# A hybrid attention and convolution encoder layer on eight cores: row scales of the last group in PSUM, FFN input with the core's own tokens in even columns, the last two queries of four heads in one step, and edge masks added by VectorE

## The chip, the cores and the metric

The kernel runs on all 8 NeuronCores of one Trainium2 chip. Each core has TensorE (matrix products, result in PSUM), VectorE, ScalarE and GpSimd for element work, and SyncE, which here only issues transfers. The cores don't talk to each other. The metric is the device time of one execution in microseconds, as the slowest core has it. Lower is better.

## What is computed

One encoder layer over x of 2 x 4096 tokens with 2048 features:

```python
h = rms_norm(x, attn_norm_w)
q, k, v, gate_b, gate_c, u = split(h @ w_in)          # 1024, 256, 256, 1024, 1024, 1024
attn = banded_attention(q, k, v, sinks)               # 8 heads, 2 of k and v, |t - s| <= 128,
                                                      # ALiBi penalty, a sink logit per head
conv = gate_b * dwconv3(gate_c * u, mix_conv_w, mix_conv_b)
x = x + concat(rms_norm(attn), rms_norm(conv)) @ w_out
h = rms_norm(x, ffn_norm_w)
g = dwconv3(h @ w_gate, ffn_conv_w, ffn_conv_b)       # 5632 features
x = x + (silu(g) * (h @ w_up)) @ w_down
return rms_norm(x, final_norm_w)
```

## The kernel before

Each core computes 1024 tokens. It also needs a neighbour on either side for the convolution of the FFN, so 1026 queries (NQ), and 129 tokens on either side for keys (EXT, 1282). Tokens that lie outside the sequence must be masked. Features are on partitions, tokens in columns. Everything lives in one SBUF tensor, so the traces name every SBUF tile "arena" and every PSUM tile "ps"; the line tells what it is.

The order on each engine is written out by hand, with semaphores between them.

- **Start.** x streams in 32 pieces from SyncE's queue, w_kv and a small mask table (kmask) from GpSimd's. k and v are computed (L482, L493).
- **Projection and attention** (x from 0 to 95 in `pe_program`). `seg(x)` is 16 products of a third of the columns (342 or 343) with one 128-feature block of w_in (L517), in bank x % 4. From x = 8 on, attention step n = x - 8 stands in front of it: `scores(n)` (L535, with a product of one row, L539, that adds the mask where a block touches an edge), `turn(n - 3)` (three transposes, L549) and `mix_values(n - 4)` (L564). There are nine steps per head: eight blocks of 128 queries (i = 1 to 8) and one of two queries (i = 9), so 72. Blocks i = 1, 2, 8, 9 have the mask product.
- **The other engines per step.** VectorE: the block's evacuation (`seg_out`), `score_min`, which adds the bias table (L969) and takes the minimum (L973), and the reciprocal of the step before (L981). ScalarE: the copies of what was turned (L790) and of the attention output (L796, L798), and the exp (L781). GpSimd: the multiply by the reciprocal (L412).
- **Convolution** beside it, from x = 24 on, in periods of nine x. In phases 6, 7 and 8 of a period ScalarE makes the middle tap (L804) and VectorE the first tap (L996), the last tap (L1001), a row scale (L1006) and three blocks' evacuations at once (L955); in phase 0 ScalarE writes the output (L810, L811).
- **Output projection** (L576, three banks in turn), with `norm_mix` (L1010) ahead of it, then for each of 16 feature blocks the residual sum (L1063), a square and h2T, the FFN input (L861).
- **FFN.** 44 chunks: `gate(c)` 48 products of 342 columns in three banks (L640), `up(c)` 32 products of 512 columns in two banks (L660), which read h2T from column 1 on. `chunk(c)` on VectorE and ScalarE (L1079 to L1093) convolves, applies silu and multiplies. After each 11 chunks follow 352 down products (L680).
- **Last group.** `last_down` (L715) runs over four parts of 512, 256, 128 and 128 tokens, in units of 512 columns: 16, 8, 4, 4 units. Behind each unit VectorE adds it to x (L1120), ScalarE squares (L901), GpSimd sums the squares (L460). Then TensorE sums over features (L692), ScalarE makes the row scale by Ln and Exp (L886, L888) in an SBUF tile, and VectorE scales the 16 feature blocks (L1107) in the gaps of the next part, and of the last part at the very end. SyncE stores each four blocks. The part sums of part p are issued behind the second unit of part p + 1.

## Time and profile before

| | |
|---|---|
| median of 3 runs | 1414.26 us (1411.98 to 1414.66) |
| profiled execution | 1412.47 us, span of the slowest core 1411.4 us |
| spans of the eight cores | 1408.7 to 1411.4 us |
| TensorE busy | 1370.8 us, 97% of the span, 8508 products |
| VectorE, ScalarE, GpSimd busy | 46%, 25%, 16% |
| VectorE busy, 105 to 200 and 200 to 300 us | 57.22 of 95 and 66.96 of 100 us |
| transfers in the first two fortieths of the span | 214 and 205 GB/s |
| GpSimd's multiply, L412 | 72 times, 1371 ns on average |

The times in a profile are those of one execution. Ends of products are modelled: the distance from one start to the next is what a product takes of TensorE, and its own duration is longer by a fixed delay. A busy TensorE here means that products follow one another.

### The profile page before, as it was taken

To read this page: it belongs to the slowest core of one execution; us is meant where nothing else is said; L and a number is where in the kernel's file an instruction comes from. 1 tells how busy PE (TensorE), PEld (TensorE's weight loads), DVE (VectorE), ACT (ScalarE), POOL (GpSimd) and SP (SyncE) were. 2 spreads that over 40 slices of the span, in tenths; PEclk is the share of its full clock that TensorE was granted. 3 is DMA by queue.
4 is the path that set the end of the run, shared out by engine and by line. 5 is a ranking of instruction groups with operands and counts; after the bars stand their busy time and mean duration, and the time that the engine had idled before them with its cause. 6 is when DMAs were issued, how large, how long until landed. Compare 5 with 4: busy or idle time off the path is not lost.

```text
span 1411.4 us, 22046 instructions; the slowest of 8 cores (1408.7 to 1411.4 us)
## 1 busy us (share of the span) xinstructions
PE 1370.8 (97%) x8508; PEld 798.5 (57%) x8508; DVE 650.5 (46%) x946; ACT 351.9 (25%) x656; POOL 218.8 (16%) x267
## 2 busy tenths in 40 slices
PE   5999999999999999999999999999999999999995
PEld 3666666666666555554455554445555445555475
DVE  4665666655533444443234444234444323444366
ACT  4645566643222311110011110001111001111231
POOL 1134555530010000000000000000000000100332
PEclk9999999999999999999999999999999999999997
DMA  9993333345972844453555443537544354951023
GB/s 214 205 155 57 59 61 61 61 60 94 255 119 44 127 75 75 75 75 56 83 82 85 76 74 54 82 55 117 75 75 75 56 83 73 164 80 16 1 88 153
DMA packets 34502, 126.15 MB, mean 89 GB/s; under 512 B 3936, under 2 KB 4064, under 8 KB 32352
## 3 DMA queue, kind: packets, MB, share of 16 engines
q0 software_dynamic: 23360, 97.30, 45.0%
q1 hardware_dynamic: 11040, 27.44, 5.9%
q8 instruction: 70, 1.15, 0.3%
q14 instruction: 32, 0.26, 0.1%
HBM read 213.63 MB, written 8.39 MB: 157 GB/s over the span
## 4 chain that ended last, share of the span: by engine, by line
PE 91%; DVE 3%; DMA 2%; issue 2%; ACT 2%; POOL 0%; SPq 0%; ACTq 0%; DVEq 0%; POOLq 0%
PE ps L640 22%; PE ps L660 21%; PE ps L680 16%; PE ps L517 14%; PE ps L576 8%; PE ps L715 3%; DMA arena<-xA 2%; DVE arena L1107 1%; PE ps L549 1%; PE ps L564 1%; PE ps L535 1%; PE ps L493 1%; PE ps L482 1%; PE ps L570 0%; DVE arena L1120 0%
## 5 line engine op out<-in xcount | busy, mean ns | idle before, releaser
L640 PE MATMUL ps<-arena 128*128 128x342 bf16 x2112 | 317.3, 308 | 0.0
L660 PE MATMUL ps<-arena 128*128 128x512 bf16 x1408 | 315.5, 380 | 0.0
L640 PEld LDWEIGHTS ps<-arena 128*128 128x128 bf16 x2112 | 205.9, 98 | 110.4
L517 PE MATMUL ps<-arena 128*128 128x342 bf16 (+1 forms) x1536 | 236.9, 309 | 0.1
L660 PEld LDWEIGHTS ps<-arena 128*128 128x128 bf16 x1408 | 137.9, 98 | 164.4 <-issue 0.2
L680 PE MATMUL ps<-arena 128*128 128x512 bf16 x1056 | 228.4, 379 | 0.0
L875 ACT ACTIVATE arena<-arena 128x1024 f32<-128x1024 f32 x44 | 54.6, 1241 | 607.1 <-DVE arena L1079 607.1
L517 PEld LDWEIGHTS ps<-arena 128*128 128x128 bf16 x1536 | 145.5, 97 | 68.4 <-issue 0.4
L680 PEld LDWEIGHTS ps<-arena 128*128 128x128 bf16 x1056 | 103.4, 98 | 124.6
L1079 DVE TENSOR_TENSOR arena<-ps,arena 128x1026 f32<-128x1026 f32 x44 | 54.0, 1227 | 207.9 <-PE ps L640 207.8
L1102 DVE TENSOR_TENSOR arena<-ps,arena 128x512 f32<-128x512 f32 x96 | 66.5, 692 | 156.5 <-PE ps L680 156.4
L576 PE MATMUL ps<-arena 128*128 128x342 bf16 x768 | 113.9, 308 | 2.0 <-DVE arena L1063 1.0
L412 POOL TENSOR_SCALAR arena<-arena 128x384 bf16<-128x384 f32 (+1 forms) x72 | 98.7, 1371 | 99.7 <-DVE arena L981 97.1
L576 PEld LDWEIGHTS ps<-arena 128*128 128x128 bf16 x768 | 74.2, 97 | 41.6 <-issue 4.3
L1082 DVE SCALAR_TENSOR_TENSOR arena<-arena 128x1024 f32<-128x1024 f32 x44 | 56.7, 1288 | 63.6 <-ACT arena L875 63.6
L1088 DVE TENSOR_TENSOR arena<-arena 128x1024 f32<-128x1024 f32 x44 | 54.0, 1226 | 57.0 <-ACT arena L878 57.0
L715 PE MATMUL ps<-arena 128*128 128x128 bf16 (+2 forms) x704 | 79.3, 277 | 0.6 <-DVE arena L1093 0.6
L878 ACT ACTIVATE arena<-arena 128x1024 f32<-128x1024 f32 x44 | 46.5, 1058 | 124.5 <-DVE arena L1085 124.5
L391 POOL DMA_DIRECT2D arena<-w_gate x44 | 23.3, 529 | 322.3 <-PE ps L640 314.8
L715 PEld LDWEIGHTS ps<-arena 128*128 128x128 bf16 x704 | 55.9, 100 | 24.5 <-issue 1.6
L391 POOL DMA_DIRECT2D arena<-w_up x44 | 23.3, 530 | 266.4 <-PE ps L660 266.4
L1085 DVE SCALAR_TENSOR_TENSOR arena<-arena 128x1024 f32<-128x1024 f32 x44 | 56.6, 1285 | 4.6
(96 smaller groups left out, 972.3 us busy)
## 6 DMA issues: line engine op xcount, KB each, us to landing
arena<-w_gate POOLq DMA_DIRECT2D x44, 512.0 KB, 5.9
arena<-w_up POOLq DMA_DIRECT2D x44, 512.0 KB, 6.0
arena<-w_down POOLq DMA_DIRECT2D x16, 1408.0 KB, 11.8
arena<-w_in POOLq DMA_DIRECT2D x32, 512.0 KB, 6.2
arena<-xT SPq DMA_DIRECT2D x16, 513.0 KB, 17.5
arena<-w_out POOLq DMA_DIRECT2D x16, 512.0 KB, 6.2
arena<-xB SPq DMA_DIRECT2D x16, 321.0 KB, 16.2
arena<-xA SPq DMA_DIRECT2D x16, 320.0 KB, 15.6
```

The source lines that it names most:

```text
L412: e.tensor_scalar_mul(out=m.pn[n % 3][0:nq, :], in0=m.pf[n % 2][0:nq, 0:384], scalar1=m.st[0:nq, ST_RCP + n % 3:ST_RCP + n % 3 + 1]).then_ ...
L517: ins = e.matmul(ps[:, bk * 512:bk * 512 + n], lhsT=m.wob[:, (b + 4) % 8, kc, :], rhs=m.h1T[:, kc, c0:c0 + n], start=(kc == 0), stop=(kc = ...
L576: return e.matmul(ps[:, bk * 512:bk * 512 + SEG], lhsT=m.wob[:, (36 + dc) % 8, kc, :], rhs=m.mixT[:, kc, k * SEG:(k + 1) * SEG], start=(kc ...
L640: ins = e.matmul(ps[:, (GATE_BANK + k) * 512:(GATE_BANK + k) * 512 + SEG], lhsT=m.gub[:, sl, kc, :], rhs=m.h2T[:, kc, SEG * k:SEG * (k + 1 ...
L660: ins = e.matmul(ps[:, off:off + w], lhsT=m.gub[:, sl, kc, :], rhs=m.h2T[:, kc, cc:cc + w], start=(kc == 0), stop=(kc == 15))
L680: ins = e.matmul(ps[:, bk * 512:(bk + 1) * 512], lhsT=m.wdb[k % 2][:, kc, f0:f0 + 128], rhs=m.actb[ab][:, kc, half * 512:(half + 1) * 512] ...
L715: ins = e.matmul(ps[:, bk * 512 + q * nt:bk * 512 + (q + 1) * nt], lhsT=m.wdb[b][:, kc, f0:f0 + 128], rhs=m.actb[ab][:, kc, t0:t0 + nt], s ...
L875: e.activation(out=m.abuf, in_=m.gbuf[:, 1:1025], func=AF.Identity, scale=par[:, P_FW1 + c:P_FW1 + c + 1], bias=par[:, P_FB + c:P_FB + c + ...
L1079: e.tensor_tensor(out=g.rearrange("p (a b) -> p a b", a=3, b=SEG), in0=m.thirds(GATE_BANK, 0, SEG), in1=m.r2bc.rearrange("p (a b) -> p a b ...
L1082: e.scalar_tensor_tensor(out=a, in0=g[:, 0:1024], scalar=par[:, P_FW0 + c:P_FW0 + c + 1], in1=a, op0=ALU.mult, op1=ALU.add).then_inc(s.f2, 1)
L1085: e.scalar_tensor_tensor(out=a, in0=g[:, 2:1026], scalar=par[:, P_FW2 + c:P_FW2 + c + 1], in1=a, op0=ALU.mult, op1=ALU.add).then_inc(s.f2, 1)
L1102: e.tensor_tensor(out=xr, in0=ps[:, bk * 512:(bk + 1) * 512], in1=xr, op=ALU.add).then_inc(s.dn_add, 1)
```

## The change

Four things.

1. **Attention steps.** The last two queries of the four heads that share a key head are gathered into a tile of eight rows (q9) and make one step of 258 key columns; a group has 33 steps, so there are 66. Their output goes back with four ScalarE copies and one square.
2. **Masks.** The products of one row are gone. kmask is now a table of 128 rows; VectorE adds the part that a block needs between bias and minimum (L1033), in place. The minimum now writes its unused result over its input. There are 26 such sums: blocks 1 (129 columns), 2 (1), 8 (127) of each head, and the two steps of eight rows (129).
3. **FFN input.** h2T holds the core's 1024 tokens in columns 0 to 1023, then the right and the left neighbour. It is written by two ScalarE instructions per block (1025 and 1 columns). `up` reads from column 0. In `chunk` the left neighbour's gate column is scaled by a VectorE product of its own (L1147).
4. **Last group.** The column sums of part p go to bank p, and the row scale is written back over them in PSUM, where VectorE reads it. ScalarE multiplies the last part by the final norm's weight in place, unit by unit, so that one VectorE product of 512 columns scales four feature blocks. The last unit's squares go straight to TensorE, and GpSimd scales the last four blocks from an SBUF copy of the row scale.

```diff
 def att(n):
-    hq, i = n // 9, n % 9 + 1
-    return hq, i, (128 if i < 9 else 2)
+    g, r = n // 33, n % 33
+    if r == 32:
+        return 4 * g, 9, 8, NL
+    return 4 * g + r // 8, r % 8 + 1, 128, 384
...
+EDGE = {1: (0, 129, 0), 2: (0, 1, 128), 8: (257, 127, 130), 9: (129, 129, 130)}
...
     def scores(n):
...
-        ins = e.matmul(ps[0:nq, bk * 512:bk * 512 + 384], lhsT=m.qT[:, hq, c0:c0 + nq], rhs=m.kT[:, hq // 4, k0:k0 + 384],
-                       start=True, stop=i not in edge)
-        if i in edge:
-            o, w = edge[i]
-            ins = e.matmul(ps[0:nq, bk * 512 + o:bk * 512 + o + w], lhsT=m.ones[0:1, 0:nq], rhs=m.kmask[0:1, k0 + o:k0 + o + w],
-                           start=False, stop=True)
+        q = m.qT[:, hq, c0:c0 + nq] if i < 9 else m.q9[:, hq // 4, :]
+        ins = e.matmul(ps[0:nq, bk * 512:bk * 512 + nk], lhsT=q, rhs=m.kT[:, hq // 4, k0:k0 + nk], start=True, stop=True)
...
     def score_min(n):
...
         e.wait_ge(s.sadd, n + 1)
-        e.tensor_scalar(out=m.junk[0:nq, :], in0=sb[0:nq, :], scalar1=1.0, scalar2=None, op0=ALU.mult, op1=ALU.min,
+        if i in EDGE:
+            o, w, k = EDGE[i]
+            e.tensor_tensor(out=sb[0:nq, o:o + w], in0=sb[0:nq, o:o + w], in1=m.kmask[0:nq, k:k + w], op=ALU.add).then_inc(s.sedge, 1)
+            e.wait_ge(s.sedge, edges_to(n))
+        e.tensor_scalar(out=sb[0:nq, 0:nk + 1], in0=sb[0:nq, 0:nk + 1], scalar1=1.0, scalar2=None, op0=ALU.mult, op1=ALU.min,
                         accum_out=st[0:nq, ST_MIN + n % 3:ST_MIN + n % 3 + 1]).then_inc(s.smin, 1)
...
-        e.activation(out=m.h2T[:, dc, :], in_=m.xres[:, dc, :], func=AF.Copy,
-                     scale=par[:, P_W2 + dc:P_W2 + dc + 1]).then_inc(s.h2c, 1)
+        w2 = par[:, P_W2 + dc:P_W2 + dc + 1]
+        e.activation(out=m.h2T[:, dc, 0:1025], in_=m.xres[:, dc, 1:1026], func=AF.Copy, scale=w2)
+        e.activation(out=m.h2T[:, dc, 1025:1026], in_=m.xres[:, dc, 0:1], func=AF.Copy, scale=w2).then_inc(s.h2c, 1)
...
     def up(c):
...
-        rg = _ranges(1, 1024)
+        rg = _ranges(0, 1024)
...
     def chunk(c):
...
-        e.tensor_tensor(out=g.rearrange("p (a b) -> p a b", a=3, b=SEG), in0=m.thirds(GATE_BANK, 0, SEG),
+        left = (GATE_BANK + 2) * 512 + SEG - 1
+        e.tensor_tensor(out=g[:, 0:1], in0=ps[:, left:left + 1], in1=m.r2bc[:, 1025:1026], op=ALU.mult).then_inc(s.f2, 1)
+        e.tensor_tensor(out=g[:, 1:1027].rearrange("p (a b) -> p a b", a=3, b=SEG), in0=m.thirds(GATE_BANK, 0, SEG),
                         in1=m.r2bc.rearrange("p (a b) -> p a b", a=3, b=SEG), op=ALU.mult).then_inc(s.f2, 1)
...
     def part_sums(p):
...
-        if p >= 1:
-            e.wait_ge(s.r3, 2 * p - 1)
         for q in range(r):
-            ins = e.matmul(ps[:, 7 * 512:7 * 512 + nt], lhsT=m.onesf, rhs=m.acc3[p % 2][:, q * nt:(q + 1) * nt],
-                           start=(q == 0), stop=(q == r - 1))
+            ins = e.matmul(ps[:, p * 512:p * 512 + nt], lhsT=m.onesf, rhs=m.acc3[p % 2][:, q * nt:(q + 1) * nt],
+                           start=(q == 0), stop=(q == r - 1 and not last))
+        if last:
+            e.wait_ge(s.sq3s, units)
+            for q in range(r):
+                ins = e.matmul(ps[:, p * 512:p * 512 + nt], lhsT=m.onesf, rhs=m.sq3[(units - 1) % 2][:, q * nt:(q + 1) * nt],
+                               start=False, stop=(q == r - 1))
...
     def part_scales(p):
...
-        e.activation(out=rr, in_=rr, func=AF.Exp, scale=-0.5).then_inc(s.r3, 1)
+        e.activation(out=r3, in_=rr, func=AF.Exp, scale=-0.5).then_inc(s.r3, 1)
+        if p == 3:
+            e.wait_ge(s.r3, 8)
+            e.activation(out=rr, in_=rr, func=AF.Exp, scale=-0.5).then_inc(s.r3, 1)
...
+            if p == 3:
+                e.wait_ge(s.sq3s, u + 1)
+                for dc in range(dc0, dc0 + r):
+                    x = m.xres[:, dc, 1 + t0:1 + t0 + nt]
+                    ins = e.activation(out=x, in_=x, func=AF.Copy, scale=par[:, P_WF + dc:P_WF + dc + 1])
+                ins.then_inc(s.xw, 1)
...
     def final_scale(p, dc):
...
-        e.scalar_tensor_tensor(out=x if p == 0 else m.yt[p][:, dc, :], in0=x, scalar=par[:, P_WF + dc:P_WF + dc + 1],
-                               in1=m.r3bc[p % 2][:, 0:nt], op0=ALU.mult, op1=ALU.mult).then_inc(s.yo, 1)
+        e.scalar_tensor_tensor(out=x if p == 0 else m.yt[p][:, dc, :], in0=ps[:, p * 512:p * 512 + nt],
+                               scalar=par[:, P_WF + dc:P_WF + dc + 1], in1=x, op0=ALU.mult, op1=ALU.mult).then_inc(s.yo, 1)
+
+    def final_quarter(q):
+        nt = PARTS[3][1]
+        e.wait_ge(s.xw, q + 1)
+        e.tensor_tensor(out=m.yt[3][:, 4 * q:4 * q + 4, :], in0=ps[:, 3 * 512:3 * 512 + nt].unsqueeze(1).to_broadcast([128, 4, nt]),
+                        in1=m.xpart(3, 4 * q, 4), op=ALU.mult).then_inc(s.yo, 1)
```

TensorE, the end of the first head and the two queries behind it, before (L535 scores, L539 mask, L549 turn, L564 values, L517 projection):

```order
L535 MATMUL ps<-arena 128x384
L539 MATMUL ps<-arena 128x127
L549 MATMUL ps<-arena 128x128 x3
L564 MATMUL ps<-arena 128x128 x3
L517 MATMUL ps<-arena 128x342 x16
L535 MATMUL ps<-arena 2x384
L539 MATMUL ps<-arena 2x129
```

The same engine and place after (L572 scores, L581 turn, L596 values, L553 projection):

```order
L572 MATMUL ps<-arena 128x384
L581 MATMUL ps<-arena 128x128 x3
L596 MATMUL ps<-arena 128x128 x3
L553 MATMUL ps<-arena 128x342 x16
L572 MATMUL ps<-arena 128x384
```

The products of one row (L539) are gone, and behind the first head's last block comes the next head's first.

VectorE, one convolution window, from the first tap to the third block's evacuation, before (L969 bias, L973 minimum, L981 reciprocal, L996 and L1001 taps, L1006 row scale, L955 evacuation):

```order
L996 SCALAR_TENSOR_TENSOR arena<-arena 128x1026
L969 TENSOR_TENSOR arena<-ps,arena 128x384
L973 TENSOR_SCALAR arena<-arena 128x385
L981 RECIPROCAL arena<-arena 128x1
L1001 SCALAR_TENSOR_TENSOR arena<-arena 128x1026
L969 TENSOR_TENSOR arena<-ps,arena 128x384
L973 TENSOR_SCALAR arena<-arena 128x385
L981 RECIPROCAL arena<-arena 128x1
L1006 TENSOR_TENSOR arena<-arena 128x1026
L955 TENSOR_TENSOR arena<-ps,arena 128x342 x3
```

And after, in the third such window (L1025 copy of the sink, L1027 bias, L1033 the mask's sum, L1035 minimum, L1043 reciprocal, L1058 and L1063 taps, L1068 row scale):

```order
L1058 SCALAR_TENSOR_TENSOR arena<-arena 128x1026
L1025 COPY arena<-arena 128x1
L1027 TENSOR_TENSOR arena<-ps,arena 128x384
L1033 TENSOR_TENSOR arena<-arena 128x129
L1035 TENSOR_SCALAR arena<-arena 128x385
L1043 RECIPROCAL arena<-arena 128x1
L1063 SCALAR_TENSOR_TENSOR arena<-arena 128x1026
L1025 COPY arena<-arena 128x1
L1027 TENSOR_TENSOR arena<-ps,arena 128x384
L1033 TENSOR_TENSOR arena<-arena 128x1
L1035 TENSOR_SCALAR arena<-arena 128x385
L1043 RECIPROCAL arena<-arena 128x1
```

Two of its steps now have a mask's sum (L1033) and the copy of a sink between the taps.

ScalarE, the last part, before (L901 square, L886 Ln, L888 Exp):

```order
L901 ACTIVATE arena<-arena 128x512 x4
L886 ACTIVATE arena<-ps,arena 128x128
L888 ACTIVATE arena<-arena 128x128
L901 ACTIVATE arena<-arena 128x512 x2
L886 ACTIVATE arena<-ps,arena 128x128
L888 ACTIVATE arena<-arena 128x128
```

And after (L949 square, L954 weight copy, L931 Ln, L933 Exp to PSUM, L936 Exp to SBUF):

```order
L949 ACTIVATE arena<-arena 128x512
L954 ACTIVATE arena<-arena 128x128 x4
L931 ACTIVATE arena<-ps,arena 128x128
L933 ACTIVATE ps<-arena 128x128
L949 ACTIVATE arena<-arena 128x512
L954 ACTIVATE arena<-arena 128x128 x4
L949 ACTIVATE arena<-arena 128x512
L954 ACTIVATE arena<-arena 128x128 x4
L931 ACTIVATE arena<-ps,arena 128x128
L933 ACTIVATE ps<-arena 128x128
L936 ACTIVATE arena<-arena 128x128
```

Each square of the last part is followed by four copies, and the last Ln by two Exp.

## Rows read from the trace of the kernel before

**Rows 1.** Chain of waits, core 1, FFN: start us, us, what.

```profile
549.24 7.05 PE ps L640 x48
556.29 7.01 PE ps L660 x32
...
633.60 75.97 PE ps L680 x352
```

**Rows 2.** Timeline of TensorE, attention: start us, us, engine line op out<-in.

```profile
120.81 2.49 PE L517 MATMUL ps<-arena 128*128 128x342 bf16 x16
123.14 0.32 PE L535 MATMUL ps<-arena 128*128 128x384 bf16 x1
...
123.63 2.49 PE L517 MATMUL ps<-arena 128*128 128x342 bf16 x16
...
128.77 0.33 PE L535 MATMUL ps<-arena 128*128 128x384 bf16 x1
...
129.53 2.51 PE L517 MATMUL ps<-arena 128*128 128x343 bf16 x16
131.97 0.32 PE L535 MATMUL ps<-arena 128*2 128x384 bf16 x1
...
132.72 2.50 PE L517 MATMUL ps<-arena 128*128 128x343 bf16 x16
```

**Rows 3.** Timeline of all engines, one convolution window.

```profile
257.88 0.33 PE L535 MATMUL ps<-arena 128*128 128x384 bf16 x1
...
258.59 0.55 DVE L969 TENSOR_TENSOR arena<-ps,arena 128x384 f32<-128x384 f32 x1
...
259.26 0.56 DVE L973 TENSOR_SCALAR_CACHE_REDUCE arena<-arena 128x385 bf16<-128x385 f32 x1
...
260.59 1.23 ACT L804 ACTIVATE arena<-arena 128x1026 f32<-128x1026 f32 x1
...
264.67 2.07 POOL L412 TENSOR_SCALAR arena<-arena 128x384 bf16<-128x384 f32 x1 [3.29 <-DVE arena L981]
...
269.36 0.55 DVE L969 TENSOR_TENSOR arena<-ps,arena 128x384 f32<-128x384 f32 x1
...
273.06 0.47 ACT L790 ACTIVATE arena<-ps 128x384 bf16<-128x384 bf16 x1
...
273.67 0.33 PE L549 MATMUL ps<-arena 128*128 128x128 bf16 x3 [0.22 <-ACT arena L790]
```

**Rows 4.** Timeline of all engines, last group (idle time and releaser in brackets).

```profile
1362.19 2.90 DVE L1107 SCALAR_TENSOR_TENSOR arena<-arena 128x512 f32<-128x512 f32 x3
...
1368.43 0.68 DVE L1120 TENSOR_TENSOR arena<-ps,arena 128x512 f32<-128x512 f32 x1
1369.03 1.40 DVE L1107 SCALAR_TENSOR_TENSOR arena<-arena 128x512 f32<-128x512 f32 x2
...
1377.22 1.10 PE L692 MATMUL ps<-arena 128*128 128x256 f32 x4 [2.06 <-POOL arena L460]
...
1378.17 11.62 PE L715 MATMUL ps<-arena 128*128 128x128 bf16 x176
...
1391.21 5.08 PE L715 MATMUL ps<-arena 128*128 128x128 bf16 x88
...
1398.66 0.64 ACT L901 ACTIVATE arena<-arena 128x512 f32<-128x512 f32 x1 [3.25 <-DVE arena L1120]
1399.50 2.06 POOL L460 TENSOR_TENSOR arena<-arena 128x512 f32<-128x512 f32 x1 [2.79 <-ACT arena L901]
1401.82 2.04 PE L692 MATMUL ps<-arena 128*128 128x128 f32 x8 [5.53 <-POOL arena L460]
...
1404.88 4.29 DVE L1107 SCALAR_TENSOR_TENSOR arena<-arena 128x128 f32<-128x128 f32 x16 [4.28 <-ACT arena L888]
```

**Rows 5.** Windows, tail: stretch, us, busy times (x count), granted clock, DMA share, GB/s.

```profile
1380.00:1382.00 2.00, 2.00 (x22) 2.00 (x20) 0.00 (x0) 0.38 (x1) 0.79 (x1) 0.50 0.63 236
```

**Rows 6.** Timeline of all engines, start of the output projection.

```profile
344.40 3.65 PE L576 MATMUL ps<-arena 128*128 128x342 bf16 x24 [0.52 <-DVE arena L1010]
```

More of the change, by code:

```diff
@@ L454, in pool_program @@
         u0 = sum(len(part_units(q)) for q in range(p))
-        for j in range(1, len(part_units(p))):
+        for j in range(1, len(part_units(p)) - (1 if p == 3 else 0)):
             u = u0 + j
@@ L686, in part_sums @@
         r = 512 // nt
-        done = sum(len(part_units(q)) - 1 for q in range(p + 1))
-        e.wait_ge(s.acc3s, done)
-        if p >= 1:
-            e.wait_ge(s.r3, 2 * p - 1)
+        units = sum(len(part_units(q)) for q in range(p + 1))
+        last = p == len(PARTS) - 1
+        e.wait_ge(s.acc3s, units - p - 1 - (1 if last else 0))
         for q in range(r):
-            ins = e.matmul(ps[:, 7 * 512:7 * 512 + nt], lhsT=m.onesf, rhs=m.acc3[p % 2][:, q * nt:(q + 1) * nt],
-                           start=(q == 0), stop=(q == r - 1))
+            ins = e.matmul(ps[:, p * 512:p * 512 + nt], lhsT=m.onesf, rhs=m.acc3[p % 2][:, q * nt:(q + 1) * nt],
[5 more added lines that the diff above has]
+                               start=False, stop=(q == r - 1))
         ins.then_inc(s.st3_mm, 1)
@@ L792, in values_out @@
     def values_out(n):
-        hq, i, nq = att(n)
+        hq, i, nq, nk = att(n)
         c0 = 128 * (i - 1)
         e.wait_ge(s.pv_mm, n + 1)
+        if i == 9:
+            for h in range(4):
+                ins = e.activation(out=m.mixT[:, hq + h, 1024:1026], in_=ps[:, 7 * 512 + 2 * h:7 * 512 + 2 * h + 2], func=AF.Copy,
+                                   scale=par[:, P_AW + hq + h:P_AW + hq + h + 1])
+            ins.then_inc(s.ave, 1)
+            e.activation(out=m.sq[:, hq:hq + 4, 1024:1026], in_=ps[:, 7 * 512:7 * 512 + 8].rearrange("p (a b) -> p a b", a=4, b=2),
+                         func=AF.Square).then_inc(s.ave, 1)
+            return
         e.activation(out=m.mixT[:, hq, c0:c0 + nq], in_=ps[:, 7 * 512:7 * 512 + nq], func=AF.Copy,
@@ L1130, in add_last @@
         e.wait_ge(s.r3, 2 * len(PARTS))
-        for dc in range(16):
-            final_scale(len(PARTS) - 1, dc)
+        for q in range(3):
+            final_quarter(q)
     for c in range(GRP):
```

165 lines of the change are left out of this document (101 added, 64 removed).

## The prediction

> **What bounds the kernel now.** I read the chain of waits first. From 539 us on it is TensorE alone, 7.05 us for 48 gate products, 7.01 for 32 up products, 75.97 for 352 down products [rows 1]: one instruction follows the other and nothing is waited for. A gain there must shorten the products themselves. Two places are different, and the reader should look for them in the timeline. One is the attention stretch (83 to 314 us), where TensorE has slack only in some steps. The other is the tail behind 1355 us, where it stands waiting for GpSimd (2.06 and 5.53 us) and where the last product ends 15.1 us ahead of the end of the span (1391.21 + 5.08 = 1396.3 against 1411.4) [rows 4].
>
> **Attention.** One step is a block of queries: scores, turn, sums, and then 16 projection products as filling. A plain step takes 0.49 us (123.14 to 123.63) and its filling 2.33 (120.81 to 123.14). The step with a wide mask product takes 0.76 (128.77 to 129.53): the mask costs 0.27. The step of two queries takes 0.75, and the filling ahead of it 2.44 instead of 2.33 [rows 2]: 0.26 + 0.11 = 0.37. A mask of one column is shorter by 127 columns of 0.43 ns (2.33 us / 16 / 342): 0.21. Per head that is 2 x 0.27 + 0.21 + 0.37 = 1.1 us, over eight heads 8.9, and six steps less at 0.49 are 2.9 more.
>
> Not all of this is TensorE's to gain. From the third head on the convolution runs beside it, once every nine steps. In its window, scores start at 257.88 and the turn five steps later at 273.67, so 15.79 us; TensorE alone needs 5 x 2.82 (120.81 to 123.63) and 0.16 for the scores' 384 columns, 14.3. What binds is a chain on other engines: sum and minimum on VectorE (258.59, 259.26), exp, the middle tap on ScalarE (260.59), then VectorE without a gap through taps, row scale and three blocks' sums until 269.36, ScalarE's convolution output, its copy at 273.06, the turn at 273.67 [rows 3]. A mask less on TensorE inside that window is no gain, since the same chain is waited for. So I count only: six steps 2.9; heads one and two 2.2; the first wide mask of the third head 0.27; the one-column masks of the other six heads, which lie behind the window, 1.3; and the sixth window, which has no scores left in it because the attention ends six steps earlier, 1.5. Together 8.2.
>
> The masks come back as 26 sums on VectorE (three per head, one in each of the two steps of eight rows). The trace has no sum of 129 columns with both inputs in SBUF. Above it lies the one of 384 columns, 0.55 us [rows 3]; that of 512 is 0.68 [rows 4], so 1.02 ns per column, which makes 0.29 us for 129 columns and 0.16 for one. Each also waits for the one ahead: sum to minimum is 0.67 us for an operation of 0.55, so 0.13 [rows 3]. I take 0.43 for a wide one and 0.3 for a narrow one, 0.05 for the copy of the sink. With 33 steps for four heads they drift against the nine of the convolution. Counted out, the five windows hold 3, 4, 3, 2 and 1 of the 13 that matter, worth 1.3, 1.5, 1.3, 0.85 and 0.35: 5.3 us of longer chain, all of it on TensorE. The other 13 lie in steps where VectorE idles for its input. The two steps of eight rows still pay 0.4. GpSimd's multiply took 2.07 us at 264.67 beside VectorE's tap [rows 3]; three of the window's sums would be issued beside such a one, and between 0 and 0.5 us each is lost, I take 0.7 in all. Attention: -8.2 + 5.3 + 0.4 + 0.7 = **-1.8**. Its bounds: -11 if every sum hides, +15 if each of the 13 stands behind a whole multiply (-2.5 + 13 x 1.37, the mean of the multiply in the table). The norm of the attention half starts six steps earlier, so the 0.52 us that the output projection waits for it [rows 6] goes: **-0.5**.
>
> The mechanism of the 0.7 has a rule. The Trainium skill (SBUF — State Buffer, Who interferes with whom) says that a VectorE instruction with two SBUF inputs and a GpSimd instruction that reads SBUF exclude one another for a whole instruction. The rows agree: three scales of 512 columns took 2.90 us with GpSimd at work, two without it 1.40 [rows 4].
>
> **FFN input.** An up product takes 7.01 / 32 = 219.1 ns, a down product 75.97 / 352 = 215.8 [rows 1], both of 512 columns. Two things differ: the up products start at an odd column (byte offset 2) and change their bank each time. Gate products start even and change bank each time: 7.05 / 48 = 146.9 ns [rows 1], against 2.33 / 16 = 145.6 in one bank [rows 2]. So the bank costs some 1.3 to 1.6 ns and the odd start the rest, 1.7. All 1408 up products start even afterwards: 1408 x 1.7 = **-2.4 us**, between 0 and 4.6 (all 3.3 ns). By the Trainium skill (TensorE: Matmul & The Clock Gate, Wait — 56ns, not 53.3ns?) a product takes columns / 2.4 GHz + about 2.5 ns wherever it starts, so 215.8; by it the sum would have -4.6 here. Gate products don't change. The additional one-column product on VectorE (44 times) and the one-column copy on ScalarE (16 times) lie under 7 us of TensorE work each; without that cover they would cost some 0.2 us each, and only the last chunk has none, where last_down waits for it: **+0.1**. The mask table is now 128 rows and lands while x still streams in at the start: 133 KB more in a stretch that moved 205 to 214 GB/s (table), **+0.4**, 0 to 1.
>
> **Tail.** VectorE's final scales now take the row scale from PSUM, so one SBUF input only. A sum with one PSUM input is passed on after 0.60 us at 512 columns (1368.43 to 1369.03) [rows 4]; a scale of 512 becomes 0.60 instead of 0.97 as met, one of 256 0.34, one of 128 0.2. In part 1 VectorE then needs 6 x 0.6 + 16 x 0.6 = 13.2 us, less than the 14.5 of TensorE's 132 products of 256 columns (110 ns, between 58 for 128 [rows 4] and 216 for 512 [rows 1]), so it is up to date when the part ends. GpSimd's last sum of that part is then done about 2 us ahead of the column sums: the wait of 2.06 goes. On this core that wait also brought a stretch at the lower clock, 1.2 GHz, granted 0.50 between 1380 and 1382 [rows 5]: 176 products took 11.62 us where 88 took 5.08 [rows 4], so 1.5 us, and it goes with it. Between 1389.8, where the 176 end, and 1391.2 lie the next column sums, 1.0, and a wait of 0.4; it goes too. TensorE ends 2.1 + 1.5 + 0.4 = 4.0 us earlier, at 1392.3 on this trace's time.
>
> Behind the last product, now: 2.4 to the square (VectorE's sum stands behind eight scales), 0.8 to GpSimd's sum, 2.3 for that (2.06 beside scales), 3.1 for column sums and two functions, 4.3 for 16 scales, 2.2 for the store [rows 4]: 15.1. After: sum starts after 0.6 and takes 0.68, square with its hand-over 0.8, column sums of it directly 1.3 (2.04 if cold), meanwhile four weight copies on ScalarE (4 x 0.27, an estimate below the 0.47 of its copy of 384 columns [rows 3]), two functions 0.9, three products of 512 columns at 0.60 and GpSimd's beside them 1.9, last store issued 0.5 later, landing 2.6 since four stores now start within 1.7 us. 9.3 us, so -5.8; with 4.0 the tail gives **-9.8**, between -5 (ScalarE's 16 copies push the last row scale back, or VectorE stays behind) and -12.
>
> **Sum.** -1.8 - 0.5 - 2.4 + 0.1 + 0.4 - 9.8 = -14.0. The profiled execution had 1412.5 us with a span of 1411.4, the median is 1414.3: 1398.5 by the one, 1400.3 by the other. Forecast: **1399 us**, by itself 1395 to 1403.
>
> **Rivals.** (1) The sums on VectorE hide. For it: VectorE is busy half to two thirds of the stretch (table). Against it: the window has no gap. Attention then gives -11, total 1390. (2) VectorE and GpSimd exclude one another on each of the 13 sums, 0.5 us each in place of 0.7 in all: +5.8, 1405. (3) ScalarE binds the tail: its squares and 16 copies of the last part must fit between row scales; if the copies cost 0.47 each as its 384-column one, the last two units carry 1.6 us more, and the three products wait with them; tail -5, 1404. (4) The slower side: each of the 26 sums ends up on TensorE's path behind a multiply. Without the sums the change gains 14.0 + 6.0 = 20 us, so it is slower from 0.77 us per sum on. At 0.43 + 1.37 for each it costs 47 us, total 1441. For it: the exclusion shown above. Against: in a plain step the multiply ends before the next minimum starts. (5) The even start gives nothing and the clock falls anyway in the tail: 1403.
>
> **Chances.** Forecast 0.55, (1) 0.2, (2) 0.1, (3) and (5) 0.1, (4) 0.03, and 0.02 that the change leaves the time as it is. The range 1389 to 1407 takes in (1), (2), (3). A measurement tells 0.2%, about 3 us, from no change: faster 0.95, same 0.02, slower 0.03.
>
> **What would show it.** Right: no product with one input row, waits of the turn for ScalarE's copy of up to 1.5 us in five windows, up products at 217.3 ns, no wait ahead of the column sums of part 1, the last product ending near 1388, and 9 us from there to the end. Wrong: turns that wait outside the convolution's windows; up products at 219; VectorE's scales of 512 above 0.7 us; ScalarE without a gap in the last 8 us.

## The result, and the profile after

| | before | after |
|---|---|---|
| median | 1414.26 us (3 runs, 1411.98 to 1414.66) | 1397.59 us (4 runs, 1396.92 to 1398.19) |
| ratio | | 0.9885, 95% interval 0.9873 to 0.9898 |
| profiled execution, span of the slowest core | 1412.47, 1411.4 us | 1396.92, 1395.9 us |

In some executions the cores of a die show a lower granted clock and take longer, whatever the kernel; one before, of 1516.96 us, and all others of this kind are left out of the medians here.

The change is 16 to 17 us faster (1.15% by the ratio, 16.7 us by the medians). The forecast was 1399, with 1389 to 1407 as its range. Between the spans of the slowest cores, core 1 before and core 4 after, lie 15.5 us; on core 1 alone it is 16.4 (1411.4 to 1395.0). The sum of terms had 14.0.

The stages follow one another on TensorE, so the starts of their first products split the whole. Core 1 of both traces, in us:

| stage | before | after | difference | forecast |
|---|---|---|---|---|
| start to first scores | 83.09 | 82.53 | -0.6 | +0.4 |
| first scores to output projection | 261.31 | 256.88 | -4.4 | -2.3 |
| output projection | 118.60 | 118.60 | 0 | 0 |
| FFN up to the last group | 848.28 | 846.06 | -2.2 | -2.3 |
| last group, to the start of its last product | 84.78 | 80.11 | -4.7 | -4.0 |
| from there to the end | 15.37 | 10.79 | -4.6 | -5.8 |

The other seven cores have the same stages within 0.3 us but for three: the start (81.9 to 84.2 before and 81.7 to 83.5 after, so nothing is read from it), the last group before (83.1 to 86.6, against 80.11 on all eight after) and the end (14.1 to 15.4 before, 10.8 to 11.4 after). Core 4, the slowest after, has 83.48 in the first row.

The page's groups of instructions, after (line engine op, out<-in, shapes, count | busy us, mean ns | idle before). The trace lacks some records of products (1364 of the 1408 up products, L692, are there). No product with one input row is left. Of TensorE's two waits in the output projection before, 0.5 for the norm and 1.0 for a residual sum, the second alone is left (L608):

```profile
L692 PE MATMUL ps<-arena 128*128 128x512 bf16 x1364 | 303.8, 379 | 2.5 <-issue 0.2
...
L608 PE MATMUL ps<-arena 128*128 128x342 bf16 x768 | 113.9, 308 | 1.5 <-DVE arena L1130 1.0
...
L1147 DVE TENSOR_TENSOR arena<-ps,arena 128x1 f32<-128x1 f32 x44 | 7.0, 158 | 203.4 <-PE ps L672 203.0
...
L751 PE MATMUL ps<-arena 128*128 128x128 bf16 (+2 forms) x700 | 77.5, 272 | 0.6 <-DVE arena L1162 0.4
```

**FFN.** The chain of waits of core 1, after (start us, us, what), answers to [rows 1]:

```profile
537.10 6.96 PE ps L692 x32
544.06 7.05 PE ps L672 x48
...
628.10 75.97 PE ps L712 x352
```

32 up products take 6.96 instead of 7.01. From start to start, over all up products, one takes 217.4 ns where the forecast wrote 217.3. Gate and down products are unchanged.

**Attention.** What TensorE waited for in the stretch, core 4, after (engine line waited for: us in total, times, longest us). There are two waits in each of five windows. The second of each is the one that the forecast named, for ScalarE's copy (L826); the first is for GpSimd's multiply (L442), which it did not name. Before, the turn's waits of both kinds came to 1.8 in all.

```profile
PE ps L581 <- POOL arena L442: 5.6, 5, 1.5
PE ps L581 <- ACT arena L826: 5.0, 5, 1.5
```

One such window, timeline of core 4:

```profile
207.89 0.55 DVE L1027 TENSOR_TENSOR arena<-ps,arena 128x384 f32<-128x384 f32 x1
...
208.90 0.29 DVE L1033 TENSOR_TENSOR arena<-arena 128x129 f32<-128x129 f32 x1 [0.46 <-DVE arena L1027]
209.32 0.56 DVE L1035 TENSOR_SCALAR_CACHE_REDUCE arena<-arena 128x385 f32<-128x385 f32 x1
...
210.18 2.07 POOL L442 TENSOR_SCALAR arena<-arena 128x384 bf16<-128x384 f32 x1 [4.10 <-DVE arena L1043]
...
211.12 0.55 DVE L1027 TENSOR_TENSOR arena<-ps,arena 128x384 f32<-128x384 f32 x1
...
211.77 0.16 DVE L1033 TENSOR_TENSOR arena<-arena 128x1 f32<-128x1 f32 x1
212.06 0.56 DVE L1035 TENSOR_SCALAR_CACHE_REDUCE arena<-arena 128x385 f32<-128x385 f32 x1
...
212.50 0.33 PE L581 MATMUL ps<-arena 128*128 128x128 bf16 x3 [1.51 <-POOL arena L442]
```

The first step's sum of 129 columns stands between bias and minimum, 1.43 us from one to the other where [rows 3] has 0.67 (about 0.35 of this is a pause ahead of the sum that the others don't have, and that nothing here explains). The reciprocal and GpSimd's multiply come behind that minimum, and the turn at 212.50 waits 1.51 for the multiply. The next step's sum of one column makes 0.94 of the 0.67; behind it follow the row scale and the blocks' evacuation, and TensorE's other wait. The sum of one column also starts inside the multiply (210.18 to 212.25) and takes its usual 0.16.

**Tail.** Timelines of core 4, after, TensorE, then VectorE, then ScalarE (L723 and L728 column sums, L751 last_down, L1176 scales, L1195 the sum of a unit into x, L1182 wide scales); they answer to [rows 4]:

```profile
1368.57 1.09 PE L723 MATMUL ps<-arena 128*128 128x256 f32 x4
1369.49 9.99 PE L751 MATMUL ps<-arena 128*128 128x128 bf16 x176
...
1380.27 5.08 PE L751 MATMUL ps<-arena 128*128 128x128 bf16 x88
1387.04 1.13 PE L723 MATMUL ps<-arena 128*128 128x128 f32 x8 [1.70 <-POOL arena L491]
1388.84 1.13 PE L728 MATMUL ps<-arena 128*128 128x128 f32 x8 [0.67 <-ACT arena L949]
...
1385.15 2.16 DVE L1176 SCALAR_TENSOR_TENSOR arena<-ps,arena 128x128 f32<-128x128 f32 x8 [1.47 <-ACT ps L933]
1387.23 0.68 DVE L1195 TENSOR_TENSOR arena<-ps,arena 128x512 f32<-128x512 f32 x1
...
1390.98 1.89 DVE L1182 TENSOR_TENSOR arena<-ps,arena 128x512 f32<-128x512 f32 x3 [1.00 <-ACT ps L933]
...
1383.14 1.28 ACT L954 ACTIVATE arena<-arena 128x128 f32<-128x128 f32 x4
...
1384.77 0.28 ACT L933 ACTIVATE ps<-arena 128x128 f32<-128x128 f32 x1
```

The wait of 2.06 ahead of the column sums of part 1 is gone, and 176 products take 9.99 us instead of 11.62. The wait was there on all eight cores before, the 11.62 only on core 1, whose rows the forecast read: on the other seven the 176 products took 9.99 behind the same wait. On cores 3, 5, 6 and 7 the last group therefore gains 3.0 and not 4.7; on cores 0, 2 and 4 a wait of 2.40 ahead of the next column sums goes instead (0.42 to 0.46 on the others), and on core 4 with it a lower clock (5.71 us for 88 products). In the window that answers to [rows 5] the granted clock is 1.00, the level of 2.4 GHz:

```profile
1380.00:1382.00 2.00, 2.00 (x36) 1.99 (x36) 0.97 (x2) 1.39 (x4) 0.00 (x0) 1.00 0.85 332
```

Behind the last product things are not as forecast. It ends at 1385.35 (1380.27 + 5.08), but VectorE adds its block only at 1387.23: eight scales stand ahead of that sum, and these waited for the row scale of part 2 (L933 at 1384.77), which stood on ScalarE behind four weight copies (L954 at 1383.14). The rest of the forecast's sum behind the last product (square, column sums, functions, scales, store) holds within 0.15 us each.

### The profile page after: what moved, and what is told of

Same layout as the page of the kernel before. It is cut to its first block, busy times and chain, and to the rows that moved or that the text cites. A ratio compares the mean times of both kernels' runs of the same rounds, so it can differ in the third digit from the quotient of the medians.

```text
span 1395.9 us, 21823 instructions; the slowest of 8 cores (1394.3 to 1395.9 us)
## 1 busy us (share of the span) xinstructions
PE 1353.0 (97%) x8373; PEld 794.4 (57%) x8442; DVE 644.4 (46%) x984; ACT 354.4 (25%) x666; POOL 207.5 (15%) x262
## 3 DMA queue, kind: packets, MB, share of 16 engines
q8 instruction: 69, 1.13, 0.3%
## 4 chain that ended last, share of the span: by engine, by line
PE 88%; DVE 4%; issue 3%; DMA 2%; ACT 2%; SPq 0%; DVEq 0%; ACTq 0%
PE ps L672 22%; PE ps L692 21%; PE ps L712 16%; PE ps L553 12%; PE ps L608 8%; PE ps L751 5%; DMA arena<-xB 1%; DMA arena<-xA 1%; DVE arena L1027 1%; PE ps L529 1%; PE ps L518 1%; PE ps L596 1%; PE ps L581 1%; PE ps L602 0%; DVE arena L1068 0%
## 5 line engine op out<-in xcount | busy, mean ns | idle before, releaser
L692 PE MATMUL ps<-arena 128*128 128x512 bf16 x1364 | 303.8, 379 | 2.5 <-issue 0.2
L553 PE MATMUL ps<-arena 128*128 128x342 bf16 (+1 forms) x1536 | 235.7, 308 | 0.1
L692 PEld LDWEIGHTS ps<-arena 128*128 128x128 bf16 x1408 | 137.3, 98 | 163.0 <-issue 0.5
L712 PE MATMUL ps<-arena 128*128 128x512 bf16 x1035 | 227.3, 379 | 1.1
L553 PEld LDWEIGHTS ps<-arena 128*128 128x128 bf16 x1536 | 146.1, 97 | 69.0 <-issue 0.4
L608 PE MATMUL ps<-arena 128*128 128x342 bf16 x768 | 113.9, 308 | 1.5 <-DVE arena L1130 1.0
L442 POOL TENSOR_SCALAR arena<-arena 128x384 bf16<-128x384 f32 (+1 forms) x66 | 89.4, 1354 | 92.8 <-DVE arena L1043 91.3
L1147 DVE TENSOR_TENSOR arena<-ps,arena 128x1 f32<-128x1 f32 x44 | 7.0, 158 | 203.4 <-PE ps L672 203.0
L608 PEld LDWEIGHTS ps<-arena 128*128 128x128 bf16 x768 | 74.3, 97 | 40.8 <-issue 3.5
L751 PE MATMUL ps<-arena 128*128 128x128 bf16 (+2 forms) x700 | 77.5, 272 | 0.6 <-DVE arena L1162 0.4
L751 PEld LDWEIGHTS ps<-arena 128*128 128x128 bf16 x704 | 54.3, 98 | 24.4 <-issue 1.5
```

Source lines behind the costliest of these rows:

```text
L442: e.tensor_scalar_mul(out=m.pn[n % 3][0:nq, 0:nk], in0=m.pf[n % 2][0:nq, 0:nk], scalar1=m.st[0:nq, ST_RCP + n % 3:ST_RCP + n % 3 + 1]).the ...
L553: ins = e.matmul(ps[:, bk * 512:bk * 512 + n], lhsT=m.wob[:, (b + 4) % 8, kc, :], rhs=m.h1T[:, kc, c0:c0 + n], start=(kc == 0), stop=(kc = ...
L608: return e.matmul(ps[:, bk * 512:bk * 512 + SEG], lhsT=m.wob[:, (36 + dc) % 8, kc, :], rhs=m.mixT[:, kc, k * SEG:(k + 1) * SEG], start=(kc ...
L692: ins = e.matmul(ps[:, off:off + w], lhsT=m.gub[:, sl, kc, :], rhs=m.h2T[:, kc, cc:cc + w], start=(kc == 0), stop=(kc == 15))
L712: ins = e.matmul(ps[:, bk * 512:(bk + 1) * 512], lhsT=m.wdb[k % 2][:, kc, f0:f0 + 128], rhs=m.actb[ab][:, kc, half * 512:(half + 1) * 512] ...
L751: ins = e.matmul(ps[:, bk * 512 + q * nt:bk * 512 + (q + 1) * nt], lhsT=m.wdb[b][:, kc, f0:f0 + 128], rhs=m.actb[ab][:, kc, t0:t0 + nt], s ...
```

## The experiments

Times are medians; the stretch is that from the first scores to the output projection, on core 1. The diffs are excerpts: semaphore waits and counters that go with a change are left out.

### Leaving out the 26 sums

```diff
-        if i in EDGE:
-            o, w, k = EDGE[i]
-            e.tensor_tensor(out=sb[0:nq, o:o + w], in0=sb[0:nq, o:o + w], in1=m.kmask[0:nq, k:k + w], op=ALU.add)...
```

> The changed kernel without the 26 mask sums on VectorE (L1033); the masks are then not added at all, so this part of the computation is missing, and nothing takes its place. Theory 1 (the forecast's terms): the sums lengthen the chain in the windows of the convolution by 5.3, the eight-row steps by 0.4, exclusion with GpSimd 0.7, so the stretch from the first scores to the output projection (256.9 us in the changed kernel) loses 6.4 and becomes 250.5, the whole 1391.2. Theory 2 (the stretch gained 4.4 instead of the forecast 2.3 because the sums are partly hidden in the windows): it loses 4.3, to 252.6, the whole 1393.3. Theory 3 (the sums are hidden everywhere, and the longer windows come from having more steps beside the convolution): below 1, the whole 1397. By all of them TensorE's waits for turned blocks stay in the windows at what the convolution alone costs, 1.1 to 1.4 us in all per window, as in the kernel before.

The wait for the sum goes with it. 1392.62 us, ratio 0.9852 (0.9835 to 0.9870); the stretch takes 251.55 instead of 256.88: the sums cost 5.3 us. The waits fall from 10.6 to 5.3 in all:

```profile
PE ps L581 <- ACT arena L826: 3.5, 5, 0.8
PE ps L581 <- POOL arena L442: 1.8, 5, 0.5
```

Where they fall is told by the starts of the scores of steps 25, 34, 43, 52 and 61, which stand at the end of each window and just ahead of the waits it brings (the first window's are at 70.8 and 78.2; us from the first scores, core 1):

```
             step 25   34      43      52      61      output projection
before       72.43   100.05  127.93  155.54  183.26    261.31
after        69.55    98.36  127.20  155.97  184.14    256.88
no sums      69.56    97.23  124.45  151.82  179.19    251.55
13 on PE     70.08    97.93  125.30  152.64  180.10    252.24
```

(The row "before" counts its own 72 steps.) Up to step 25 the sums cost nothing. From one entry to the next they then cost 1.1, 1.6, 1.4, 0.8 and 0.4, together 5.3; the forecast had 1.3, 1.5, 1.3, 0.85 and 0.35 for the five windows. Of the sizes expected, theory 2's total of 4.3 and theory 1's of 6.4 both miss. What theory 1 had beside the windows, 0.4 for the steps of eight rows and 0.7 for exclusion with GpSimd, is what is absent.

### All masks on TensorE, and 13 of them

```diff
+        if on_pe(n):
+            o, w, k = EDGE[i]
+            ins = e.matmul(ps[0:nq, bk * 512 + o:bk * 512 + o + w], lhsT=m.ones[0:1, 0:nq], rhs=m.kmask[0:1, k:k + w],
+                           start=False, stop=True)
```

with `on_pe` true for all 26 masks (the sum on VectorE then falls away), and in the second kernel only for the 13 whose steps meet a window.

> The changed kernel with all 26 masks as one-row products on TensorE again (as in the kernel before, but read from the new table) and no sum on VectorE. It has 66 steps, so against the kernel before it isolates the six steps, the column start and the tail. Theory 1: outside the windows each wide mask costs TensorE 0.27 and each one-column mask 0.21, and 13 of the masks lie outside; inside they are covered by the chain. So 13 x 0.25 = 3.2 us more than without any mask (1391.2), 1394.4, that is 3 us faster than the changed kernel. Theory 2 (sums cost 4.3): 1396.5, 1 us faster than the changed kernel. Theory 3 (sums hidden everywhere): 26 products of which half count, 3 us slower than the changed kernel, 1400.6.

> The changed kernel with the 13 masks whose steps meet the convolution's window (from the third head on, phases 6, 7, 8 and 0 of the nine projection steps) as one-row products on TensorE, the other 13 as sums on VectorE. Theory 1: the window's chain is as short as without sums, and the products lie where TensorE waits anyway: 5.3 + 0.7 less, 1391.6. Theory 2: 3.8 us less, 1393.8. Theory 3 (the windows are long for another reason): no gain or a loss up to 13 x 0.27 = 3.5, so 1397.6 to 1401.

All 26: 1395.78 us, ratio 0.9876 (0.9861 to 0.9892). The stretch is 254.67, so 26 products cost 3.1 over no mask at all; 2.5 of these fall ahead of step 25 (72.04 there against 69.56), where TensorE has no slack. The waits in the windows fall to 3.1.

The kernel with 13 gave 1392.10 and 1392.88 us at first, and was timed again:

> The same as c_hybrid, timed again since most of its executions were disturbed: its one clean profile had the stretch at 252.2 us against 256.9, so 4.7 less than the changed kernel, 1392.9. If the gain is lost elsewhere in the kernel: 1397.

1392.38 us, ratio 0.9851 (0.9834 to 0.9867), 5.2 below the changed kernel. The stretch is 252.24, so 0.7 over no mask at all, and TensorE waits 3.6:

```profile
PE ps L590 <- ACT arena L835: 3.6, 5, 1.1
```

That shows the mechanism from the other side. Ahead of the windows a sum on VectorE is free, and the eight products there cost 2.0 (72.04 against 70.08), so a quarter of a microsecond each; in a window it is the reverse: of the 0.7 that the 13 products cost, 0.5 lies ahead of step 25, where two of them stand, and the other 11 cost 0.2 together. The remaining five masks, between windows and behind the last, cost 0.5 as products. The gain of 5.2 lies between theory 1's 6.0 and theory 2's 3.8.

### Leaving out the masks in the kernel before

```diff
-        if i in edge:
+        if False:
```

> The kernel before, with its 72 steps, without any mask product on TensorE; the masks are then not added at all. It splits what the stretch from the first scores to the output projection gained: 261.3 us before, 251.5 in the changed kernel without its sums, 9.8 in all. Theory 1 (the forecast's split): masks 2.2 + 0.3 + 1.3 = 3.8, so 257.5; the other 6.0 belong to the six steps, the sixth window and the norm's wait (forecast 4.4 + 0.5). Theory 2 (mask products inside the windows cost as well, being on the chain from scores to turn): 8 x 0.75 = 6, so 255.3, and the steps are worth 3.8.

One execution, 1409.85 us, so only its trace is used. The stretch takes 258.02, so the mask products were worth 3.3: 2.25 ahead of step 25, and 0.1 to 0.3 in each period behind it, about the one narrow mask that stands outside the window there (0.21). In the windows they were covered. The text above gives theory 1 a split of 3.8 for the masks, but its 2.2 for heads one and two holds their two steps of two queries, 2 x 0.37. Without these the forecast has 3.1 for masks (1.5 + 0.27 + 1.3) and 5.6 for the rest (2.9 for six steps, 0.74, 1.5 for the sixth window, 0.5 for the norm's wait).

For that rest, from 258.02 to 251.55, 6.5 us are measured. Ahead of step 25 it is 0.6 (70.18 here, forecast 0.74), in the next four periods 0.4 (forecast nothing; the two-query steps with the longer filling of [rows 2] would fit, but no run tells), and behind them 5.5 (forecast 4.9).

### The start column and the bank

```diff
-        rg = _ranges(0, 1024)
+        rg = _ranges(1, 1024)
```

> The changed kernel, but the up products read the FFN input from column 1 on again (tokens shifted by one, so the output is that of another input for this half of the FFN); nothing else moves. Theory 1 (the odd start costs 1.7 ns a product): an up product takes 219.0 ns instead of 217.4, 1408 x 1.6 = 2.3 us more, 1399.9. Theory 2 (the gain came from something else that moved with the layout, such as ScalarE's writing or the table of row scales): 217.4 ns, 1397.6.

1399.72 us, ratio 0.9903 (0.9888 to 0.9919); an up product takes 219.0 ns again:

```profile
538.12 7.01 PE ps L692 x32
```

Nothing but the start column differs (the products read tokens shifted by one), so theory 1 holds. What remained above 215.8 is the other experiment:

```diff
-        for kc in range(16):
-            for (cc, w, off) in rg:
+        for (cc, w, off) in rg:
+            for kc in range(16):
```

and the same exchange in `gate` (but for the first chunk, which follows its input) and in the output projection's blocks 2 to 15.

> The changed kernel with another order of the products in three places: each bank gets its 16 products one after the other (gate from the second chunk on, up, and the output projection's blocks 2 to 15), instead of a change of bank at each product. The same products and weights are used. Theory 1 (the change of bank costs 1.3 to 1.6 ns a product): up falls from 217.4 to 215.8 ns, gate from 146.8 to 145.5; (1408 x 1.6 + 2064 x 1.3 + 672 x 1.3) = 5.8 us less, 1391.8. Theory 2 (what is left above 215.8 is the weights' coming from another place than down's, or the reuse of the input): 217.4 and 146.8 stay, 1397.6.

1391.62 us, ratio 0.9848 (0.9832 to 0.9863): 6.0 less for an exchange of two loops. Chain of waits:

```profile
536.86 6.91 PE ps L693 x32
543.77 6.97 PE ps L673 x48
```

An up product takes 215.9 ns and a gate product 145.3, the output projection 117.56 us instead of 118.60. By the Trainium skill (TensorE: Matmul & The Clock Gate, Wait — 56ns, not 53.3ns?) a product takes columns / 2.4 GHz and about 2.5 ns, an estimate of 215.8 for 512 columns. The trace agrees for this form with 215.9; with an alternating bank 217.4 and with an odd start as well 219.0 were measured, and there the measurement decides.

### The row scales in SBUF again

```diff
-        e.scalar_tensor_tensor(out=..., in0=ps[:, p * 512:p * 512 + nt], scalar=..., in1=x, ...)
+        e.scalar_tensor_tensor(out=..., in0=x, scalar=..., in1=m.r3bc[p % 2][:, 0:nt], ...)
```

Exp then writes this SBUF tile for the first three parts.

> The changed kernel with the row scales of the first three parts of the last group in SBUF again (Exp writes there, VectorE's scale reads two SBUF inputs); the last part and its weight copies stay. Theory 1 (VectorE with two SBUF inputs and GpSimd's sums exclude one another): scales of 512 columns take 0.97 on average beside GpSimd's sums instead of 0.66, the wait ahead of the column sums of part 1 (about 2 us) comes back, and with it on some cores a stretch at 1.2 GHz; the last product starts 4 us later and the end is 4 to 6 us later, 1401.6 to 1403.6. Theory 2 (VectorE's scale itself is faster from PSUM, GpSimd has no part in it): a scale alone takes more than 0.66 with two SBUF inputs too. Theory 3 (the shorter tail is due to the last part's four wide products alone): the last product starts as now, 1397.6.

1402.23 us, ratio 0.9937 (0.9904 to 0.9970), 4.6 more. VectorE's scales of 512 columns, as a group, then three without GpSimd's sum ahead of them and three with it (timeline, core 1):

```profile
L1178 DVE SCALAR_TENSOR_TENSOR arena<-arena 128x512 f32<-128x512 f32 x15 | 13.4, 941 | 0.3 <-ACT arena L935 0.3
```

```profile
1359.49 2.06 DVE L1178 SCALAR_TENSOR_TENSOR arena<-arena 128x512 f32<-128x512 f32 x3
...
1364.24 3.14 DVE L1178 SCALAR_TENSOR_TENSOR arena<-arena 128x512 f32<-128x512 f32 x3
```

Three take 2.06 when no sum of GpSimd's is running as they start, as from PSUM, so theory 2 falls: the source alone changes nothing. A scale takes 735 to 754 ns when it starts first. One that starts while a GpSimd sum is running takes 1576 to 1607, or 978 where that sum has 0.43 left; GpSimd's sums, 1.09 alone, take up to 1.65 beside the scales. By the rule cited ahead of the result (the Trainium skill, SBUF — State Buffer, Who interferes with whom) the two exclude one another. The trace agrees for these two instructions, and with one input in PSUM none of 16 is stretched (745 ns on average), though most of them run beside a sum.

The waits return: 1.35 ahead of the column sums of part 1 on all eight cores, where theory 1 had about 2. The last product starts 2.0 later on cores 1, 2, 4, 5 and 6, and there most of the loss lies behind it: the end takes 13.9 to 14.3 us instead of 10.8 to 11.4, with a wait of 3.06 and a granted clock of 0.50 behind it (core 1). Cores 0, 3 and 7 have a second wait, of 2.29, ahead of the last product instead. On core 0 slower products follow it (TensorE, core 0):

```profile
1374.83 5.08 PE L751 MATMUL ps<-arena 128*128 128x128 bf16 x88
1382.19 1.13 PE L723 MATMUL ps<-arena 128*128 128x128 f32 x8 [2.29 <-POOL arena L491]
1383.16 6.70 PE L751 MATMUL ps<-arena 128*128 128x128 bf16 x88
```

```profile
1383.00:1387.00 4.00, 4.00 (x43) 3.99 (x43) 0.00 (x0) 3.22 (x10) 1.09 (x1) 0.57 0.08 30
```

The same 88 products take 6.70 after that wait and 5.08 ahead of it, with a granted clock of 0.57 over these 4 us, near the 1.2 GHz level. So a wait of 2.3 cost 1.6 more here; on core 3 the same wait cost nothing more (88 products in 5.08). Both last stages together take 3.9 to 5.3 us more than in the changed kernel, on every core.

### The last part, three ways

Undoing its wide scales: 16 VectorE scales of 128 columns, no weight copies, no share for GpSimd.

```diff
-        for q in range(3):
-            final_quarter(q)
+        for dc in range(16):
+            final_scale(3, dc)
```

> The changed kernel with the last part of the last group scaled as the other parts are, by 16 VectorE instructions of 128 columns that take the weight themselves; no weight copies on ScalarE, no share for GpSimd, no second Exp. Row scales in PSUM, the last squares straight to TensorE and the six other edits stay. Theory 1 (the copies delay the Exp of part 2, and through VectorE's queue the last sum): that sum starts some 1.4 us earlier, which pays for 16 x 0.26 = 4.15 in place of 1.9 us of scales at the end but for 0.9 us: 1398.0 to 1398.5. Theory 2 (the copies lie beside other work and cost nothing): the four wide scales are worth their 2.3 us, less 0.5 for a smaller last store: 1399.4 to 1400. Theory 3 (the end is set by the stores' landing alone): 1397.6.

1397.39 us (1397.03 to 1397.76), ratio 0.9887 (0.9873 to 0.9902), against 1397.59: this part of the change brings nothing. The end takes 10.6 to 10.8 us, against 10.8 to 11.4. VectorE, core 7:

```profile
1386.68 0.68 DVE L1176 TENSOR_TENSOR arena<-ps,arena 128x512 f32<-128x512 f32 x1
...
1390.37 4.23 DVE L1157 SCALAR_TENSOR_TENSOR arena<-ps,arena 128x128 f32<-128x128 f32 x16 [0.93 <-ACT ps L923]
```

Without the copies the last sum starts 0.3 after the end of the last product (at 1386.36 on this core) instead of 1.9, and the 16 scales then take 4.23 instead of 1.89: what one gives the other takes. Theory 1 named that exchange and expected it to cost 0.4 to 0.9; it cost nothing.

Undoing the direct squares: the last unit's squares go through GpSimd again, and TensorE's products for them (L728) fall away.

```diff
-        for j in range(1, len(part_units(p)) - (1 if p == 3 else 0)):
+        for j in range(1, len(part_units(p))):
```

> The changed kernel with one part of the last group's edit undone: GpSimd sums the last unit's squares too (1.09 us a sum), and TensorE's last column sums wait for that, in place of taking them from the square directly. The scales from PSUM and the wide scales stay. Theory 1 (this step stands on the path behind the last product): 1.09 and a hand-over of 0.1 to 0.2 more, less the four products that go, so 1.0 more, 1398.4. Theory 2 (GpSimd's sum of the unit before ends the wait anyway, in the changed kernel at 1387.04 on core 4, where the square ends at 1388.7): no change, 1397.5.

1399.20 us, ratio 0.9896 (0.9880 to 0.9911), 1.6 more; from the start of the last product to the end 13.0 to 13.5 us on the eight cores instead of 10.8 to 11.4. In that stage it is 2.1, twice the 1.0 of theory 1: TensorE now stands idle for 4.79 us, and its column sums run at the lower clock, 0.52 granted, and take 2.04 instead of 1.13 (core 0, timeline and windows):

```profile
1390.12 2.04 PE L723 MATMUL ps<-arena 128*128 128x128 f32 x8 [4.79 <-POOL arena L491]
```

```profile
1390.00:1392.00 2.00, 1.88 (x8) 1.78 (x8) 0.00 (x0) 0.05 (x1) 0.00 (x0) 0.52 0.63 236
```

Another order. Ln and Exp of part 2 ahead of the second unit's copies, the last square ahead of the third's, and the fourth unit scaled by VectorE with its weight, so that it has no copies:

```diff
             u += 1
             if j == 1 and p >= 1:
                 part_scales(p - 1)
+            if p == 3:
+                if j == 3:
+                    weigh(2)
+                elif j < 2:
+                    weigh(j)
```

> The changed kernel with another order at the very end: Ln and Exp of part 2 stand ahead of ScalarE's copies of the last part's second unit; the square of the last unit ahead of the copies of the third; GpSimd scales the third unit, and VectorE the fourth by four products that take the weight themselves, so its four copies are gone. In the changed kernel VectorE's last sum started 1.8 us after the last product, behind eight scales that waited for that Exp. Theory 1 (that queue sets the end): the sum starts 0.5 us after the last product instead of 1.8, and the end is 1.3 to 1.9 us earlier, 1395.9. Theory 2 (the end is set by GpSimd and the landing of the last store): no more than 0.3 us, 1397.4.

1396.11 us, ratio 0.9878 (0.9862 to 0.9894), 1.5 less; from the start of the last product to the end 9.6 to 9.9 us. On core 1 the last product starts at 1384.67 and ends at 1384.89; VectorE's last sum stands at 1385.40, 0.5 behind that end instead of 1.9:

```profile
1383.33 2.16 DVE L1186 SCALAR_TENSOR_TENSOR arena<-ps,arena 128x128 f32<-128x128 f32 x8
1385.40 0.68 DVE L1205 TENSOR_TENSOR arena<-ps,arena 128x512 f32<-128x512 f32 x1
```

### The three together

> The three changes that may help together: 13 masks on TensorE inside the windows, products grouped by bank, and the other order at the very end. If each holds as its own theory 1 says, 6.0 + 5.8 + 1.7 less than the changed kernel, 1384; if the terms are as their theories 2, near 1393.

**1384.34 us** (1383.85 to 1385.12), ratio 0.9798 (0.9781 to 0.9816): 13.3 below the changed kernel and 30 below the one before. Apart they gave 5.2, 6.0 and 1.5, so 12.7. They add up, as they lie in separate stages: on core 1 the stretch is 252.1 us, the output projection 117.6, the FFN up to the last group 840.4, the end 9.7.

## Why the prediction was right, and where its steps missed

- **Where the time is.** Right: FFN and output projection changed by products alone, attention and tail by waits.
- **Attention, the five windows, 5.3.** Right in total (5.3 measured) and to 0.2 in each window; the eight sums ahead of step 25 that no window meets cost nothing, as said. That also ends rival 1, by which the sums hide.
- **Attention, eight-row steps 0.4 and exclusion 0.7.** Wrong: nothing of either was found. The kernel without sums is 5.3 faster in the stretch and not 6.4. None of the 26 sums was longer than 296 ns, on any core. The forecast had the right count, as three of them did start inside a GpSimd multiply, but these took as long as the others: the exclusion that it carried over from the scales of 512 columns didn't reach them, and here the measurement decides against the rule that it named. That also rules out rivals 2 and 4.
- **Attention, the gain of 8.2 (8.7 with the norm).** Too small: 9.8 (261.31 to 251.55). The masks were sized nearly right (3.3 for 3.1); the removed steps, the sixth window and the norm's wait were under-counted by 0.8 (6.5 for 5.6), of which most lies behind the fifth window. Together with the 1.1 above these misses made the stretch 2.1 better than forecast.
- **FFN input, -2.4.** Right: -2.2 in the stage, 217.4 ns. The split of the 3.3 ns in 1.7 for the odd start and 1.6 for the bank comes out as 1.6 and 1.5 in the two runs (219.0, 217.4, 215.9). Rival 5 falls in both halves: the even start gives 1.6 ns, and on no core did the clock fall ahead of the last product.
- **Start, +0.4.** Not to be told: cores differ by 1.8 us among themselves in it.
- **Tail, TensorE's end 4.0 earlier.** Nearly, on the core whose rows it read: 4.7. On four of the eight cores it is 3.0. The 1.5 for the lower clock was a term of core 1 alone, since the same wait on the other cores had no such stretch behind it. The run with row scales in SBUF brings waits back on every core, and a lower clock ahead of the last product on two of them (0 and 7). VectorE's prices were too low (a scale of 512 at 0.66 and not 0.60, 256 at 0.39 and not 0.34, 128 at 0.26 and not 0.20), but its queue still kept up.
- **Tail, 15.1 to 9.3 behind the last product.** The step that failed is "sum starts after 0.6": it started after 1.9, behind scales whose row scale ScalarE's weight copies held up. That is rival 3's cause, ScalarE, though in smaller size (end at 10.5 instead of 9.3, tail -9.3 instead of -9.8 as forecast and -5 as in the rival). The copies themselves took 0.29 each instead of 0.27; it is their place in the queue that cost. Also mis-sized is what the wide scales bring: they and their copies together are worth nothing (1397.39 without them). What made the end shorter is the row scale in PSUM, which empties VectorE's queue, and the direct squares, worth 2.1 in that stage.
- **The sum.** -14.0 against -16.5 in the table of core 1: 1.0 is the start, 2.1 attention, 0.7 the last group, and the end is 1.2 short. So 0.5 too much in the tail stood against 2.1 too little in attention; the closeness of 1399 to 1397.6 owes something to that, and that core 1 was the one with the lower clock helped the tail's term.

## What to carry to other kernels

Work that may go on either of two engines belongs, step by step, on the one that has slack in that step: 13 masks moved back to TensorE inside the windows were worth 5.2 us, all 26 moved only 1.8. Products with the same count and shape differ by how they are ordered: keep one bank through an accumulation and start the moving operand at an even column. At the end of a kernel look at what stands in each queue ahead of the last unit's own work, and take waits of TensorE away first where the clock falls behind them, since they are paid twice. Read such a stretch on every core before it becomes a term: here the same wait had a lower clock behind it on one core of eight.
